# First mixer's heads in the order differential, stick-breaking, plain softmax; pre-norm sums inside the fourth weight granule

### Which function is being tuned?

```python
def first_block(x, ...):
    for l in range(DEPTH):                      # DEPTH = 2
        f = swiglu(rmsnorm(x, ffn1_pre_g[l]), ...)
        x = x + 0.5 * rmsnorm(f, ffn1_post_g[l])
        m = token_mixing(rmsnorm(x, mix_pre_g[l]), w_in[l], rel_bias[l], ...)
        x = x + rmsnorm(m, mix_post_g[l])
        f = swiglu(rmsnorm(x, ffn2_pre_g[l]), ...)
        x = x + 0.5 * rmsnorm(f, ffn2_post_g[l])

def token_mixing(x, w_in, ...):
    proj = x @ w_in                             # 1024 x 3072
    o_a = chunk_band_attention(qa, ka, va, rel_bias)   # 6 heads: softmax(q k / 8 + bias) v
    o_b = diff_attention(qb, kb, vb, lam, subln_g)     # 4 heads: (softmax(map 1) - lam softmax(map 2)) v, normed
    o_c = stick_breaking_attention(qc, kc, vc)         # 6 heads: sigmoid times a running product, no softmax
    y = concatenate([o_a, o_b, o_c])
    return y @ w_out                            # 1024 x 1024
```

### What was edited?

The pairs of heads run in the order BBCCCAAA. Their outputs go to the same chunks of the concatenation as before (`CHUNK1`). The output product takes chunks 4 to 7 first and chunks 0 to 3 last, in the order 3, 0, 1, 2; 22 instead of 12 of its tiles stand in the steps, 8 of them of the second pair of output chunks (index 26). The bias tiles of A come in behind the norm of B, whose outputs have moved to another part of y. Two granules are split by VectorE instead of GpSimd, and two granules of the second output pair within the steps.

```diff
-KINDS = "AAABBCCC"
+KINDS = "BBCCCAAA"
+CHUNK1 = [3, 4, 5, 6, 7, 0, 1, 2]
+FIRST_A = KINDS.index("A")
...
-OUT_FILL = [3, 3, 2, 2, 2, 0]
-OUT_TILES = [(24, t) for t in range(8)] + [(25, t) for t in range(4)]
-B_NORM = 24
+OUT_FILL = [2, 3, 3, 2, 4, 4, 4]
+OUT_TILES = [(24, t) for t in range(8)] + [(25, t) for t in range(4)] + [(26, t) for t in range(2)]
+OUT_TILES += [(25, 4), (25, 5)] + [(26, t) for t in range(2, 8)]
+OUT1_ORDER = (1, 0)
+OUT1_LAST = (3, 0, 1, 2)
+OUT1_STEP = {29: 2, 31: 3}
+SPLIT1_DVE = 24
+B_NORM = 12
+B_LOW = 17
...
-            steps[4 * p + i].tiles = tiles[6 * i:6 * i + 6]
+            n = ([0, 8, 14, 19, 24] if p == 0 else [0, 6, 12, 18, 24])[i:i + 2]
+            steps[4 * p + i].tiles = tiles[n[0]:n[1]]
...
+            def second_tile(t):
+
+                o, n = t // 4, t % 4
+                if t == 0:
+                    pe.wait_ge(s.weights_split, mgb(l) + 26 + 1 + CR)
+                if n == 0:
+                    pe.wait_ge(s.scores_free, U + UNITS1 - 2 + o + 1 + CR)
+                tile_mm(pe, b, obank(sub, 1, o), home(sub, 1, 0), n * PAIR + o * P, m1.ohi[:, 4 + n, :],
+                        m1.olo[:, 4 + n, :], n == 0, False)
...
                 if st.sc == 0:
-                    for part in st.parts:
-                        fill(part)
+                    fill(st.tiles[:4])
+                    pe_pre_sum(pe, sub, 1)
+                    fill(st.tiles[4:])
+                if st.sc == 1:
+                    fill(st.parts[0])
                 if st.sc is not None:
                     scores(st.sc)
...
+                if n_step in OUT1_STEP:
+                    out_hi(act, b, sub, mgb(l) + 24, mgb2(l) + 12, OUT_Q, OUT1_STEP[n_step])
-            act_out(act, b, sub, mgb(l) + 24, mgb2(l) + 12, OUT_Q)
+            act_out(act, b, sub, mgb(l) + 24, mgb2(l) + 12, OUT_Q, 4)
```

```diff
                 half = len(tiles[2]) // 2
                 for t in tiles[2][:half]:
                     tile(h, 2, t)
-                if h == 1:
-                    pe_pre_sum(pe, g, 0)
                 for t in tiles[2][half:]:
                     ins = tile(h, 2, t)
-                if h == 1:
-                    pe_pre_sum(pe, g, 1)
-            for h in range(2):
-                if rest:
-                    pe.wait_ge(e.norm_log, pre(g, h))
-                for t in rest:
-                    ins = tile(h, 2, t)
             ins.then_inc(b.s.granules_done, 1)
+            pe_pre_sum(pe, g, 0)
...
             if nxt is not None:
-                for h in range(2):
-                    dve_x_sum(dve, g + 1, h, ch)
+                dve_x_sum(dve, g + 1, 0, ch)
+                fourth_lo(dve, g + 1)
+                dve_x_sum(dve, g + 1, 1, ch)
...
-            pe_up_granule(pe, b, l, f, 0, 3)
+            pe_up_granule(pe, b, l, f, 0, 3, lambda: pe_pre_sum(pe, g, 1))
```

More of the change, by code:

```diff
@@ L50 @@
 NEG = -1e30
-KINDS = "AAABBCCC"
-QKV1 = [(128 * c, 384 + 128 * c, 768 + 128 * c) for c in range(3)]
-QKV1 += [(1152 + 128 * c, 1408 + 128 * c, 1664 + 128 * c) for c in range(2)]
+KINDS = "BBCCCAAA"
+CHUNK1 = [3, 4, 5, 6, 7, 0, 1, 2]
+FIRST_A = KINDS.index("A")
+QKV1 = [(1152 + 128 * c, 1408 + 128 * c, 1664 + 128 * c) for c in range(2)]
 QKV1 += [(1920 + 128 * c, 2304 + 128 * c, 2688 + 128 * c) for c in range(3)]
+QKV1 += [(128 * c, 384 + 128 * c, 768 + 128 * c) for c in range(3)]
 IN1 = 3072
@@ L168, in schedule1 @@
         steps[28 + i].tiles, tiles = tiles[:k], tiles[k:]
+    assert not tiles
     for st in steps:
-        st.parts = [st.tiles[0:2], st.tiles[2:4], st.tiles[4:6]]
+        st.parts = [st.tiles[0:2], st.tiles[2:4], st.tiles[4:]]
         st.done_in = [[g for g, t in part if t == 7] for part in st.parts]
@@ L392, in program @@
         tb = y[:, :, :].rearrange("p k t -> p (k t)")[:, 0:6 * SEQ].rearrange("p (h c) -> p h c", h=6)
-        m1.ob, m1.sqb, m1.rb = tb[:, 0:2, :], tb[:, 2:4, :], tb[:, 4:6, :]
+        m1.sqb, m1.rb = tb[:, 0:2, :], tb[:, 2:4, :]
+        m1.ob = y[:, :, :].rearrange("p k t -> p (k t)")[:, 6 * SEQ:8 * SEQ].rearrange("p (h c) -> p h c", h=2)
         area.close()
@@ L610, in home @@
         def home(g, m, q):
+            if KIND[g] == "M1" and m == 1:
+                return (whi[2], wlo[2]) if q == 0 else (whi[0], wlo[0])
             if KIND[g] == "M2" and m == 1:
@@ L638, in sum_bank, with spare @@
             n = {"post 1": 0, "pre 0": 1, "pre 1": 2}[what]
-            return {"F1": (1, 3, 1), "M1": (6, 4, 6), "M2": (6, 6, 7), "F2": (6, 6, 7), None: (4, 4, 4)}[
+            return {"F1": (1, 3, 1), "M1": (6, 4, 6), "M2": (1,), "F2": (1,), None: (4,)}[
                 KIND[g] if g < NSTAGES else None][n]
+        def spare(g, h):
+            w = IN[g][h][1]
+            return ps[:, 2 * h:2 * h + 2, w:w + w // 2]
         def ycols(g, h):
@@ L672, in pe_pre_sum, with pe_first @@
                 pe.wait_ge(e.norm_log, post(g - 1, 1))
-            pe.matmul(ps[:, sum_bank(g, f"pre {h}"), 0:w], ones[:, 0:P], y[:, 0, c0:c0 + w],
-                      start=True, stop=True).then_inc(e.norm_sums, 1)
-        def pe_first(pe, b, g, gb, tiles, rest=()):
+            if KIND[g][1] == "1":
+                pe.matmul(ps[:, sum_bank(g, f"pre {h}"), 0:w], ones[:, 0:P], y[:, 0, c0:c0 + w],
+                          start=True, stop=True).then_inc(e.norm_sums, 1)
+                return
+            for i in range(2):
+                ins = pe.matmul(spare(g, h)[:, i, :], ones[:, 0:P], y[:, 0, c0 + i * (w // 2):c0 + (i + 1) * (w // 2)],
+                                start=True, stop=True)
+            ins.then_inc(e.norm_sums, 1)
+        def pe_first(pe, b, g, gb, tiles):
             def view(bank, h, apart=False):
@@ L747, in act_pre_norm @@
             t0, w = IN[g][h]
-            act_norm(act, pre(g, h), sum_bank(g, f"pre {h}"), r[:, t0:t0 + w])
+            act_norm(act, pre(g, h), sum_bank(g, f"pre {h}") if KIND[g][1] == "1" else spare(g, h), r[:, t0:t0 + w])
         def act_x_hi(act, g, col, h, p):
@@ L917, in sp_ffn, with pe_up_granule @@
                     load_raw(sp, b, f.gb(l) + UP_GRAN + 6 * m + q, q % 2, src, (k, PAIR))
-        def pe_up_granule(pe, b, l, f, i, q):
+        def pe_up_granule(pe, b, l, f, i, q, between=None):
             g = f.gb(l) + 4 * i + q
@@ L927, in pe_up_granule @@
             for o in range(2):
+                if o == 1 and between is not None:
+                    between()
                 for kk in range(4):
@@ L939, in pe_up_granule, with pe_out @@
             ins.then_inc(b.s.granules_done, 1)
-        def pe_out(pe, b, g, gb, qs, hi, lo, ready=None, second=None, begun=0):
+        def pe_out(pe, b, g, gb, qs, hi, lo, ready=None, second=None, begun=0, order=range(len(DOWN_Q))):
             nq = len(qs)
@@ L953, in pe_out @@
                     for kk in range(kn):
-                        k = 4 * q + kk
+                        k = 4 * order[q] + kk
                         if ready is not None and m == 0:
@@ L957, in pe_out @@
                         for o in range(2):
-                            ins = tile_mm(pe, b, obank(g, m, o), q % 2, kk * PAIR + o * P, hi[:, k, :], lo[:, k, :],
+                            ins = tile_mm(pe, b, obank(g, m, o), home(g, m, q), kk * PAIR + o * P, hi[:, k, :], lo[:, k, :],
                                           q == 0 and kk == 0, q == nq - 1 and kk == kn - 1)
                     ins.then_inc(b.s.granules_done, 1)
-            pe_late(pe, b, g, gb, [range(4 * q, 4 * q + kn) for q, kn in enumerate(qs)], hi, lo)
+            pe_late(pe, b, g, gb, [range(4 * order[q], 4 * order[q] + kn) for q, kn in enumerate(qs)], hi, lo)
         def pe_late(pe, b, g, gb, qs, hi, lo):
@@ L1008, in pe_ffn @@
                       for kk in range(4) for o in range(2)] for q in range(3)]
[L1009 to L1012, removed]
-            pe_up_granule(pe, b, l, f, 0, 3)
+            pe_first(pe, b, g, f.gb(l), tiles)
+            pe_up_granule(pe, b, l, f, 0, 3, lambda: pe_pre_sum(pe, g, 1))
             with pe.Fori(1, UP_ITERS) as i:
@@ L1078, in out_hi @@
             n = qs[q] * PAIR
-            if m not in LATE[g] and not (KIND[g] == "M2" and m == 1):
+            if m not in LATE[g] and not (KIND[g][0] == "M" and m == 1):
                 split_hi(act, b, gb + j, gb2 + j // 2, j % 2, n)
@@ L1083, in out_hi @@
                 act.wait_ge(b.s.granules_done, gb + nq * late + {0: -1, 1: 0, 2: 1, 3: 1, 4: 2, 5: 2}[q] + CR)
-            elif m == 1:
+            elif m == 1 and KIND[g] == "M2":
                 act.wait_ge(b.s.granules_done, gb - (1 - q) + CR)
+            elif m == 1 and q == 1:
+                act.wait_ge(b.s.granules_done, gb + 1 + CR)
             elif m == late and q == 0:
@@ L1101, in next_hi @@
                     if j < 2:
-                        act.wait_ge(b.s.granules_done, gb + nq * DOWN_PAIRS - 6 + j + 1 + CR)
+                        act.wait_ge(b.s.granules_done, gb + nq * DOWN_PAIRS - 6 + (1 if KIND[g] == "M1" else j) + 1 + CR)
```

(105 more changed lines are left out.)

11 lines of the change are left out of this document (6 added, 5 removed).

### What does the profiler show before the change?

One profiled execution on the slowest core, in us unless ns is written; L12 is line 12 of the kernel. 1 busy time (PEld: TensorE's weight loads), 2 busy tenths in 40 slices (PEclk: granted clock), 3 DMA queues, 4 the chain that ended last, 5 costly groups with the idle time before them and its releaser, 6 DMA issues.

```text
span 3470.2 us, 52759 instructions
## 1 busy us (share of the span) xinstructions
PE 3369.2 (97%) x21254; PEld 2937.3 (85%) x21254; DVE 1756.2 (51%) x2382; ACT 1414.8 (41%) x2394; POOL 311.8 (9%) x167
## 2 busy tenths in 40 slices
PE   8999999899999999999899999999999999999998
PEld 7887876788888888876788889879999988799998
DVE  5442556554425442556544426745665267366643
ACT  4322445432224322445433224465443344654432
POOL 0000122100000000122100002210000022100000
PEclk9999999999999999999999999999999999999999
DMA  4343321223332332311233332212222321122322
GB/s 116 96 120 102 101 61 55 61 85 96 88 101 87 95 97 88 107 55 55 61 89 92 94 100 68 55 47 73 91 91 90 101 60 53 53 72 88 95 87 86
DMA packets 330447, 287.45 MB, mean 83 GB/s; under 512 B 9666, under 2 KB 326170, under 8 KB 330294
## 3 DMA queue, kind: packets, MB, share of 16 engines
q1 hardware_dynamic: 329348, 283.90, 27.4%
q10 hardware_dynamic: 945, 1.37, 0.1%
HBM read 283.10 MB, written 5.27 MB: 83 GB/s over the span
## 4 chain that ended last, share of the span: by engine, by line
PE 86%; DVE 8%; ACT 4%; DMA 1%; issue 1%; SPq 0%; ACTq 0%; DVEq 0%
PE ps L605 22%; PE ps L606 21%; PE ps L607 21%; PE ps L651 3%; PE ps L652 3%; PE ps L653 3%; PE ps L1806 1%; PE ps L1808 1%; PE ps L1807 1%; DVE m_aconv L2249 1%; DVE y L780 1%; PE ps L1395 1%; PE ps L1419 1%; PE ps L1434 1%; DVE x L864 1%
## 5 line engine op out<-in xcount | busy, mean ns | idle before, releaser
L605 PE MATMUL ps<-xhi,whi 128*128 128x512 f32 (+2 forms) x3056 | 1057.0, 346 | 7.5 <-DVE m_aconv L2200 7.2
L606 PE MATMUL ps<-xlo,whi 128*128 128x512 f32 (+2 forms) x3056 | 1048.8, 343 | 0.0
L607 PE MATMUL ps<-xhi,wlo 128*128 128x512 f32 (+2 forms) x3056 | 1044.8, 342 | 0.0
L597 DVE TENSOR_TENSOR wlo<-raw,whi 128x1024 fp32r<-128x1024 f32 (+1 forms) x402 | 485.2, 1207 | 1099.4 <-ACT whi L590 1096.8
L590 ACT ACTIVATE whi<-raw 128x1024 fp32r<-128x1024 f32 (+1 forms) x493 | 513.2, 1041 | 1151.0 <-PE ps L607 1041.2
L605 PEld LDWEIGHTS ps<-xhi,whi 128*128 128x128 f32 x3056 | 578.4, 189 | 93.3 <-issue 17.3
L607 PEld LDWEIGHTS ps<-xhi,wlo 128*128 128x128 f32 x3056 | 577.2, 189 | 69.5
L606 PEld LDWEIGHTS ps<-xlo,whi 128*128 128x128 f32 x3056 | 577.9, 189 | 66.0 <-issue 0.5
L605 PE MATMUL ps<-hhi,whi 128*128 128x512 f32 (+2 forms) x1056 | 359.0, 340 | 1.9 <-issue 1.9
L606 PE MATMUL ps<-hlo,whi 128*128 128x512 f32 (+2 forms) x1056 | 358.0, 339 | 0.0
L607 PE MATMUL ps<-hhi,wlo 128*128 128x512 f32 (+2 forms) x1056 | 357.7, 339 | 0.0
(11 more groups left out here) (282 smaller groups left out, 5202.1 us busy)
## 6 DMA issues: line engine op xcount, KB each, us to landing
raw<-in_ffn_w_up_dram SPq DMA_DIRECT2D x176, 512.0 KB, 3.7
raw<-in_ffn_w_down_dram SPq DMA_DIRECT2D x120, 512.0 KB, 3.4
raw<-in_w_in_dram SPq DMA_DIRECT2D x94, 512.0 KB, 3.8
raw<-in_ffn_w_gate_dram SPq DMA_DIRECT2D x88, 512.0 KB, 3.7
raw<-in_w_out_dram SPq DMA_DIRECT2D x32, 512.0 KB, 3.4
raw<-in_ffn_w_down_dram SPq DMA_DIRECT2D x24, 256.0 KB, 2.7
tbias_scratch<-rev_scratch SPq DMA_DIRECT2D x1, 3072.0 KB
y<-tbias_scratch SPq DMA_DIRECT2D x6, 512.0 KB, 5.6
```

What stands on the lines that cost most here:

```text
L597: eng.tensor_tensor(lo[:, 0:n], raw[slot][:, 0:n], hi[:, 0:n].bitcast(F32), ALU.subtract).then_inc(b.s.weights_split, 1)
L605: pe.matmul(o, wh, hi[:, t0:t0 + w], start=first, stop=False)
L606: pe.matmul(o, wh, lo[:, t0:t0 + w], start=False, stop=False)
L607: ins = pe.matmul(o, wl, hi[:, t0:t0 + w], start=False, stop=last)
```

### What were the times without the change?

| | before |
|---|---|
| time, median of 3 (us) | 3469.97 |
| profiled execution, its own time (us) | 3471.96 |
| its span (us) | 3470.2 |
| TensorE matmul busy | 3369.2 us, 97% |
| TensorE weight load busy | 2937.3 us, 85% |
| VectorE busy | 1756.2 us, 51% |
| ScalarE busy | 1414.8 us, 41% |
| GpSimd busy | 311.8 us, 9% |
| mean granted clock of TensorE | 0.991 |
| chain that ended last | PE 86%, DVE 8%, ACT 4%, DMA 1%, issue 1% |

### Faster or slower?

The kernel now needs 0.58% more time.

| | before | after |
|---|---|---|
| time, median (us) | 3469.3 (4 runs, 3467.99 to 3471.78) | 3490.61 (4 runs, 3486.51 to 3491.66) |
| profiled execution, its own time / its span (us) | 3471.96 / 3470.2 | 3486.51 / 3484.8 |
| TensorE matmul busy (us) | 3369.2 | 3370.6 |
| VectorE / ScalarE / GpSimd busy (us) | 1756.2 / 1414.8 / 311.8 | 1757.3 / 1414.5 / 295.6 |
| mean granted clock | 0.991 | 0.990 |

Ratio 1.0058, 95% interval 1.0041 to 1.0076: the change made the kernel slower, by 21 us in the timed runs and by 14.6 us of span in the profiled executions. The work of TensorE is the same; what differs is waiting. First the waits of TensorE in the changed kernel (us in total, times, longest us), those rows of the list that bear on the change; they answer to the earlier trace rows.

What follows compares the result with a forecast made beforehand. TensorE, busy 97% of the span, was taken as the bound, so only waits and clock could give time. Tail 11 + clock 4 + edges 8 - new waits 4 = 19, so 3470 - 19 = 3451 us, range 3438 to 3463.

Steps and rivals of the forecast that it cites:

- What bounds the kernel: Whole kernel: TensorE, busy 97% of the span with products unchanged, so time can come only from its waits and lower-clock stretches.
- The mixer's tail: Last steps of each first-stack mixer: 11 of 13.7 us of transposes' waits for stick-breaking probabilities back, plus 4 us of clock.
- the scan is what fills VectorE in the tail: Last first-stack mixer steps: the scan, 2.35 us for a pair of heads, fills VectorE, busy 5.93 of 6 us.
- The scores of the second differential unit: Differential heads use all four score banks, so these scores wait for the first unit's exponentials, 1 us a layer.
- The edges: Between stages: second pre sum in mid fourth granule gives VectorE several us more; 8 of 9.4 us of waits back.
- the first evictions follow the later sum closely: Behind the later second pre sum: a new wait for the first evictions, 1 us a layer.
- The late output pairs' wait: First-stack mixers, about 3 us each of 9.0 us: ScalarE still waits for gate weights before evicting; wait stays, gain 0.
- New waits: Second differential unit's scores, first evictions and some at the fourth granule's end: minus 4 us together.
- The sentence on how it could end slower: Both layers: thinly filled plain softmax chain and differential start each expose several us per step, about 3482 us; slower chance 0.06.

### Why was the prediction wrong?

The change made the kernel slower by 21 us (ratio 1.0058), where a gain of 19 us, to 3451, had been forecast. The main cause is the second pre sum's new place inside the fourth weight granule of the FFN stages. On it hang, one after the other, the norm, a table load and the first SiLU on ScalarE, and ScalarE's program has the high split of the fifth granule (the first of the FFN's second pass) behind that SiLU. TensorE reached the fifth granule 2.9 us before it was split in the first stack and 5.5 us in the second, 23.0 us over six stages, and each of these waits had a stretch at its 1.2 GHz level behind or across its end (granted clock 0.81 and 0.62 in two windows of 3 us at the second FFN, 0.77 to 0.89 over 14 or 15 us around the other five). With that sum moved alone in the kernel before, in four of the six stages, the kernel took 3491.7 us instead of 3469.0, with four new waits of 3.0 us; with the fifth granule's splits put ahead of the second norm in the changed kernel it took 3461.1; with the second sum and VectorE's split back in their old order at the FFN edges and the mixers left changed, 3465.2. In the second stack the change also put ahead of the sums half of the third granule's tiles, which had stood behind them; with the second sum back ahead of the fourth granule a wait of 2.5 us was left in each FFN there.

- What bounds the kernel (TensorE's waits and clock, since its work does not change) was right: 3369.2 and 3370.6 us busy, and all of the difference is waits and clock.
- The mixer's tail was forecast to give 11 us of waits and 4 of clock. The wait for stick-breaking probabilities fell by 9.1 us (13.7 to 4.6), and the first stack's two mixers, entries included, got 10.8 us shorter, 12.4 with the FFN edges put back. The direction was right, the size about two thirds of the sum for tail and entries: transposes and scores now wait for ScalarE instead (6.8 and 4.6 us in all, 0.9 and 0.9 before), and in the second layer's mixer the clock still falls twice (0.50 at 1678 to 1681 and at 1705.2 to 1708.2 us).
- That the scan is what fills VectorE in the tail was half of it. Of the 5.93 us it took 2.34, and a mask operation took 2.60 us where its median is 0.42, while GpSimd split a weight granule beside it (rows in the last section). So by this trace about 2.2 us (2.60 less 0.42) of each layer's longest wait, 4.5 us, are that longer mask operation. The changed kernel has no split on GpSimd in its last steps (the last one starts at 598.04 us, before at 609.44), as VectorE makes two of them; how much of the gain is the order of heads and how much is this, no run separates.
- The scores of the second differential unit were forecast to wait 1 us a layer for exponentials. The scores' two new waits in the first steps, for ScalarE's queue, are 2.2 us a layer.
- The edges were forecast to give 8 of 9.4 us, with the reason that VectorE gets several microseconds more for the second sum. This is the step that failed. The wait for the sums did go, all of it. But only the wait for the sum's input was looked at, not what follows the sum: before, the fifth granule's low split ended at 711.37 us at the second FFN, 0.49 us ahead of its use. A chain with half a microsecond of slack was started 2.8 us later, while TensorE arrived earlier. In place of a gain of 8 us from the edges the six FFN stages got 24.8 us longer. There was also little to gain there: of the 9.4 us of waits for the sums 6.6 lay at the four mixer entries.
- That the first evictions follow the later sum closely was forecast, at 1 us a layer. At the entries of the second stack's mixers it cancelled the gain: the wait for the sum (1.5 and 1.6 us) went, and the wait for the eviction behind it grew from 3.6 to 6.5 us each; these stages changed by 0.6 us in all.
- The late output pairs' wait was forecast to stay at 3 us in each first-stack mixer; it fell to 1.7.
- New waits were put at 4 us, some of them "at the fourth granule's end". The place was right and the size was off by six: 23.0 us of waits, and the clock behind them, 1.5 us at the second FFN.
- The sentence on how it could end slower named the thinly filled softmax steps and the differential start. Neither did: the mixers alone are a gain.

The profiled execution of the changed kernel took 3486.5 us and its other three 3489.6 to 3491.7. The stages account for the 14.6 us of span. The other 3 to 5 us go with the clock: its mean is 0.990 in the profiled execution and 0.988 or 0.989 in the others, and a thousandth of it is some 3.5 us of this span (an estimate, 0.001 x 3485 us). In which stages it fell there is not shown. The kernel before with the moved sum alone has the same (3484.6 at 0.992 profiled, 3491.5 to 3494.3 at 0.989 and 0.990 else), the kernel with the splits ahead of the norm does not; that points to these waits, but no run shows it.

### What carries over to other kernels?

When a small producer (a sum, a norm) is moved later in the busiest engine's stream so that its input is ready, follow its output as well: list everything that stands behind it in each in-order engine's program, also work that doesn't need it. Here a weight split that needed nothing of the norm stood behind a SiLU that did. Work without that dependence belongs ahead of the wait, in the gap, and that alone turned a loss of 21 us into a gain of 8. Look first whether its own input is there: in the first stage the split moved ahead waited 5.8 us for its weights, and the norm behind it with it.

Price a wait on TensorE with the slow stretch behind it: 2.9 us of waiting cost 4.4 at the second FFN.

### What did the runs show of the hardware?

A wait of 2.9 us was followed by matmuls at about half pace for some 3.4 us (712.14 to 715.5), beginning 1.7 us after the work had resumed and not with it. At the same edge before the change TensorE was busy 2.73 and 2.86 us of two windows of 3 us, and the clock stayed at 1.00.

The table load took 1.28 us wherever it is shown, and the SiLU started 0.01 us behind it (705.64 + 1.28, then 706.93). The Trainium skill ("ScalarE: Activation LUTs", section "What ACT_TABLE_LOAD costs") gives about 1283 ns for the load, which agrees, and a drain of about 1380 ns with it, of which nothing stands ahead of the load or behind it in this trace; by the measurement a switch costs 1.28 us here.

An operation of VectorE took longer while GpSimd worked. In the kernel before, the mask ahead of the stick-breaking scan (line 1640) ran 24 times, always over 128x256 elements (ns, least, median, most), and the longest of them stood beside a split on GpSimd:

```profile
L1640 DVE TENSOR_TENSOR m_w<-m_w,later x24: 410/418/2602, 555.3 to 1672.8; 128x256 f32<-128x256 f32 x24
609.44 2.93 POOL L597 TENSOR_TENSOR wlo<-raw,whi 128x1024 fp32r<-128x1024 f32 x1 [5.13 <-ACT whi L590]
610.04 2.60 DVE L1640 TENSOR_TENSOR m_w<-m_w,later 128x256 f32<-128x256 f32 x1
```

Six of the 24 took 0.78 to 2.60 us. Each of them began 0.6 us or more after the start of such a split and ended 0.28 us after its end. Two others, which began 0.01 us after the start of a split, took the usual 0.42 us. So the overlap alone does not decide it, and what does is not shown.
